# A blocked triangular inversion on TensorE: 128x128 products of every head, or pairs of 64x64 tiles with transposes

**Profile.** How to read it: one execution, slowest core, us unless ns; L and a number is a source line. 1 busy time by engine, 2 the same in 40 slices (tenths; PEclk the granted TensorE clock), 3 DMA queues, 4 the chain that set the end, 5 groups by cost and what they waited for, 6 DMA issues and landing times. The chain is left out here.

```text
span 3007.5 us, 39147 instructions
## 1 busy us (share of the span) xinstructions
PE 2864.0 (95%) x15691; PEld 2254.1 (75%) x15691; DVE 1885.2 (63%) x2262; ACT 1452.1 (48%) x1868; POOL 37.0 (1%) x41
## 2 busy tenths in 40 slices
PE   7999899999999999999999999999889999899898
PEld 5799789788677777777777767648777777757897
DVE  4565464556888888888888852325555443445675
ACT  4221244445666767667677643212443332443554
POOL 0000000000200000000000000000000000000000
PEclk9999799999999999999999999999899999999899
DMA  5400365664999999999999987320022222200352
GB/s 183 140 1 1 127 238 183 226 226 147 390 353 346 360 350 361 351 348 359 354 357 351 364 336 149 98 98 1 15 79 92 91 95 87 85 35 29 127 184 111
DMA packets 105504, 588.79 MB, mean 196 GB/s; under 512 B 31264, under 2 KB 32336, under 8 KB 35952
## 3 DMA queue, kind: packets, MB, share of 16 engines
q1 hardware_dynamic: 104176, 584.43, 52.8%
q10 hardware_dynamic: 1152, 1.88, 0.2%
HBM read 585.20 MB, written 1.07 MB: 195 GB/s over the span
## 5 line engine op out<-in xcount | busy, mean ns | idle before, releaser
L2405 DVE TENSOR_TENSOR s_w_low<-weight_ring,s_w_high 128x2048 fp32r<-128x2048 f32 x336 | 759.8, 2290 | 109.2 <-ACT s_w_high L2345 104.8
L2345 ACT ACTIVATE s_w_high<-weight_ring 128x2048 fp32r<-128x2048 f32 x336 | 630.2, 1909 | 102.1 <-PE bank L2327 78.5
L2327 PE MATMUL bank<-s_w_high,s_tokens 128*96 128x512 f32 x1792 | 574.2, 396 | 1.6 <-DVE s_tokens L2419 1.6
L290 DVE TENSOR_TENSOR s_w_low<-weight_ring,s_w_high 128x1024 fp32r<-128x1024 f32 x254 | 308.9, 1222 | 219.8 <-ACT s_w_high L255 205.8
L255 ACT ACTIVATE s_w_high<-weight_ring 128x1024 fp32r<-128x1024 f32 x246 | 258.4, 1053 | 299.7 <-PE bank L719 272.4
L2327 PEld LDWEIGHTS bank<-s_w_high,s_tokens 128*96 128x96 f32 x1792 | 290.2, 162 | 125.4 <-DVE s_tokens L2419 1.7
L2327 PE MATMUL bank<-s_w_low,s_tokens 128*96 128x512 f32 x896 | 352.4, 393 | 0.0
L719 PE MATMUL bank<-s_x_high,s_w_low 128*128 128x256 f32 (+1 forms) x1056 | 340.5, 322 | 8.2 <-DVE s_w_low L290 8.2
L719 PE MATMUL bank<-s_x_low,s_w_high 128*128 128x256 f32 (+1 forms) x1056 | 339.1, 321 | 0.0
L719 PE MATMUL bank<-s_x_high,s_w_high 128*128 128x256 f32 (+1 forms) x1032 | 329.2, 319 | 0.0
L719 PEld LDWEIGHTS bank<-s_x_high,s_w_low 128*128 128x128 f32 x1056 | 204.2, 193 | 25.7 <-DVE s_w_low L290 12.0
(11 more groups left out here) (517 smaller groups left out, 4358.3 us busy)
## 6 DMA issues: line engine op xcount, KB each, us to landing
weight_ring<-moe_w SPq DMA_DIRECT2D x336, 1024.0 KB, 7.1
weight_ring<-ada_w SPq DMA_DIRECT2D x48, 1024.0 KB, 6.8
weight_ring<-ffn_up SPq DMA_DIRECT2D x44, 1024.0 KB, 4.8
weight_ring<-ffn_w_in SPq DMA_DIRECT2D x22, 1024.0 KB, 4.8
weight_ring<-ffn_down SPq DMA_DIRECT2D x22, 1024.0 KB, 4.7
weight_ring<-ffn_w_down SPq DMA_DIRECT2D x11, 1024.0 KB, 4.8
weight_ring<-w_rkv_cols SPq DMA_DIRECT2D x8, 1024.0 KB, 17.0
weight_ring<-moba_qk SPq DMA_DIRECT2D x8, 1024.0 KB, 13.5
```

The costliest lines, as they stand in the source:

```text
L290: K.nc.vector.tensor_tensor(self.lo[:, b, :], self.source(c, i), self.hi[:, b, :], ALU.subtract)\
L2327: last = nc.tensor.matmul(o, xs[:, e % 2, k, :], ws[:, b, c], start=(k == 0 and m == 0), stop=(k == KT - 1 and m == 2))
L2345: nc.scalar.activation(halves(whi, kind, n, i), raw(kind, n, i), ACT.Copy).then_inc(S["high"].h, 1)
L2405: V.tensor_tensor(halves(wlo, kind, n, i), raw(kind, n, i), halves(whi, kind, n, i), ALU.subtract)\
```

**Starting point.**

| | before |
|---|---|
| median of 3 runs | 2999.26 us |
| span of the profiled execution | 3007.5 us |
| TensorE products (PE) busy | 2864.0 us (95%) |
| weight loads (PEld) busy | 2254.1 us (75%) |
| VectorE (DVE) busy | 1885.2 us (63%) |
| ScalarE (ACT) busy | 1452.1 us (48%) |
| predicated copies of the levels (L1551), 120 from PSUM | 79.8 us, 723 ns each |

**Computes.**

```python
def step(S, inp):
    r_t, w_t, k_t, v_t, a_t, b_t = inp
    sa = jnp.einsum('bhvk,bhk->bhv', S, a_t)
    S = (S * w_t[:, :, None, :] + sa[..., None] * b_t[:, :, None, :]
         + v_t[..., None] * k_t[:, :, None, :])
    return S, jnp.einsum('bhvk,bhk->bhv', S, r_t)

S0 = jnp.zeros((bsz, H, N, N), jnp.float32)
_, y = lax.scan(step, S0, xs)
```

**Change tried.** In levels 1 to 5 each 128x128 product becomes two 64x64 products, on the upper left and the lower right block (`tiles`), issued so that upper and lower blocks of two groups alternate. Only the transposed inverse DT is multiplied; after its mask, TensorE transposes it (`flip`) and ScalarE copies the result whole into Dm. The W and D steps go by halves g of two groups, the D banks are 4 to 7 for the four groups, and VectorE does the masks of all four groups first and the drains and normalisation parts behind them. Level 0 and level 6 stay.

```diff
--- before.py
+++ after.py
@@ -75,7 +75,7 @@
             "mixed", "wide", "wide_read", "gate", "gate_read", "small", "kmod_made", "k_read", "summed", "floored",
             "rooted", "summed_g", "grown", "r_read", "bonus_in", "bonus_out", "x_read", "v_read")}
         self.wkv = {n: Sig(sem(f"wkv_{n}")) for n in (
-            "w_made", "w_kept", "d_made", "d_kept", "side_made", "side_kept", "eyes", "zeros", "norm_ask",
+            "w_made", "w_kept", "d_made", "d_kept", "flip_made", "flip_kept", "side_made", "side_kept", "eyes", "zeros", "norm_ask",
             "norm_root", "norm_loaded")}
         self.passing = {n: Sig(sem(f"passing_{n}")) for n in (
             "squared", "summed", "rooted", "renewed", "summed2", "squared2", "rooted2", "ready", "turned", "placed")}
@@ -1318,6 +1318,8 @@
     wc_at = lambda c, l, q: (S["w_kept"].h, 22 * c + 4 * (l - 1) + q + 1)
     dd_at = lambda c, l, q: (S["d_made"].h, 22 * c + 4 * (l - 1) + q + 1)
     dn_at = lambda c, l, q: (S["d_kept"].h, 26 * c + 4 * l + q + 1)
+    flip_at = lambda c, l, q: (S["flip_made"].h, 20 * c + 4 * (l - 1) + q + 1)
+    back_at = lambda c, l, q: (S["flip_kept"].h, 20 * c + 4 * (l - 1) + q + 1)
     side = lambda c, l: 6 * c + l
     made_at = lambda s, k: (S["side_made"].h, 2 * s + k + 1)
     kept_at = lambda s, k: (S["side_kept"].h, 2 * s + k + 1)
@@ -1377,6 +1379,25 @@
                         last = nc.tensor.matmul(o, Krow[:, j * P:(j + 1) * P], vr[:, 0, j * P:(j + 1) * P],
                                                 start=False, stop=True)
                 up(last, "side_made")
+
+            def tiles(lhsT, rhs, banks, q, sig):
+
+                def part(q, n, at):
+                    r, h = slice(at, at + 64), 4 * q + n
+                    return nc.tensor.matmul(K.ps[banks[q % 2]][r, n * P + at:n * P + at + 64], lhsT[r, h, r], rhs[r, h, r],
+                                            start=True, stop=True)
+
+                for upper, lower in ((q, q + 1), (q + 1, q)):
+                    for n in range(4):
+                        made = (part(upper, n, 0), part(lower, n, 64)) if upper == q else (part(lower, n, 64), part(upper, n, 0))
+                for last in made:
+                    up(last, sig)
+
+            def flip(DT, g):
+                for q in (2 * g, 2 * g + 1):
+                    for n in range(4):
+                        last = nc.tensor.transpose(K.ps[4 + q][:, n * P:(n + 1) * P], DT[:, 4 * q + n, :], K.ident[:, :])
+                    up(last, "flip_made")
 
             def filler(c, l, g):
                 if c == 0:
@@ -1416,32 +1437,22 @@
                         last = nc.tensor.transpose(K.ps[q][:, n * P:(n + 1) * P], G0[:, 4 * q + n, :], K.ident[:, :])
                     up(last, "w_made")
                 for l in range(1, 6):
-                    for q in range(4):
-                        pe.wait_ge(*dn_at(c, l - 1, q))
+                    for g in range(2):
+                        pe.wait_ge(*(back_at(c, l - 1, 2 * g + 1) if l > 1 else dn_at(c, 0, 2 * g + 1)))
                         if l > 1:
-                            pe.wait_ge(*kept_at(side(c, l - 1), q // 2))
-                        for n in range(4):
-                            h = 4 * q + n
-                            last = nc.tensor.matmul(K.ps[q][:, n * P:(n + 1) * P], G0[:, h, :], Dm[:, h, :],
-                                                    start=True, stop=True)
-                        up(last, "w_made")
-                    for q in range(4):
-                        pe.wait_ge(*wc_at(c, l, q))
-                        if q >= 2:
-                            pe.wait_ge(*dn_at(c, l, q - 2))
-                        o = 4 + q % 2 * 2
-                        for n in range(4):
-                            h = 4 * q + n
-                            nc.tensor.matmul(K.ps[o][:, n * P:(n + 1) * P], DT[:, h, :], Wm[:, h, :],
-                                             start=True, stop=True)
-                            last = nc.tensor.matmul(K.ps[o + 1][:, n * P:(n + 1) * P], Wm[:, h, :], DT[:, h, :],
-                                                    start=True, stop=True)
-                        up(last, "d_made")
-                        if q < 2:
-                            pe.wait_ge(*wc_at(c, l, 2 * q + 1))
-                            filler(c, l, q)
+                            pe.wait_ge(*kept_at(side(c, l - 1), g))
+                        tiles(G0, Dm, (2 * g, 2 * g + 1), 2 * g, "w_made")
+                    for g in range(2):
+                        pe.wait_ge(*wc_at(c, l, 2 * g + 1))
+                        tiles(Wm, DT, (4 + 2 * g, 5 + 2 * g), 2 * g, "d_made")
+                        if g:
+                            pe.wait_ge(*dn_at(c, l, 1))
+                            flip(DT, 0)
+                        filler(c, l, g)
+                    pe.wait_ge(*dn_at(c, l, 3))
+                    flip(DT, 1)
                 for g in range(2):
-                    pe.wait_ge(*dn_at(c, 5, 2 * g + 1))
+                    pe.wait_ge(*back_at(c, 5, 2 * g + 1))
                     pe.wait_ge(*kept_at(side(c, 5), 1))
                     for n in range(8):
                         h = 8 * g + n
@@ -1487,6 +1498,10 @@
                         if c and l == 5 and q == 1:
                             act.wait_ge(S["norm_ask"].h, 1)
                             up(nc.scalar.activation(small[:, 1, :], small[:, 1, :], ACT.Sqrt), "norm_root")
+                    for q in range(4):
+                        act.wait_ge(*flip_at(c, l, q))
+                        up(nc.scalar.activation(Dm[:, 4 * q:4 * q + 4, :].rearrange("p a t -> p (a t)"), K.ps[4 + q][:, :],
+                                                ACT.Copy), "flip_kept")
                     if c == 0 and l == 1:
                         up(nc.scalar.activation(DTs[1][:, :, :], eye, ACT.Copy), "eyes")
                 for g in range(2):
@@ -1625,20 +1640,16 @@
                     dve.wait_ge(*w_at(c, 0, q))
                     up(mask(Dm[:, t, :], level[:, 0, :], four(q)), "d_kept")
                 for l in range(1, 6):
-                    for q in range(4):
-                        dve.wait_ge(*dd_at(c, l, q))
-                        t, o = slice(4 * q, 4 * q + 4), 4 + q % 2 * 2
-                        mask(Dm[:, t, :], level[:, l, :], four(o))
-                        up(mask(DT[:, t, :], level[:, l, :], four(o + 1)), "d_kept")
-                        if q < 2:
-                            drain(c, l, q)
-                        elif c and l == 3:
-                            norm(0, q - 2)
-                            norm(0, q + 5)
-                        elif c and l == 4:
-                            norm(0, q)
-                        elif c and l == 5:
-                            norm(0, q + 2)
+                    for g in range(2):
+                        for q in (2 * g, 2 * g + 1):
+                            dve.wait_ge(*dd_at(c, l, q))
+                            t = slice(4 * q, 4 * q + 4)
+                            up(mask(DT[:, t, :], level[:, l, :], four(4 + q)), "d_kept")
+                    for g in range(2):
+                        drain(c, l, g)
+                    if c and l >= 3:
+                        for n in {3: (0, 7, 1, 8), 4: (2, 3), 5: (4, 5)}[l]:
+                            norm(0, n)
                 drain(c, 6, 1)
                 for g in range(2):
                     dve.wait_ge(*dd_at(c, 6, g))
```

**Estimate beforehand.** TensorE was taken as the limit: a level of about 11.2 us falls to 7.1, saving 40 us over ten levels; 13 us return as waits, leaving about 27 us saved and 2,972 us, range 2,956 to 2,992.

**After the run.** Run time went down by 1.5%.

The kernel after the change takes 2962.69 us (median of 4 runs, 2960.08 to 2965.48) against 3001.41 us before (4 runs, 2999.21 to 3005.34). The ratio is 0.9849 with a 95% interval of 0.9831 to 0.9866, which is 40 to 51 us; the two medians are 38.7 us apart, a little less than that. So the change made the kernel faster by 1.3 to 1.7%, more than the 27 us that were forecast and inside the forecast range.

The account below looks back on a forecast made before the run.

Parts of the forecast that it names:

- a new wait: In each level, ScalarE copies eight banks at 0.60 us, and some of the saving comes back as waits.
- pairs on different rows of the array overlap: In the levels' tiles, work on different rows overlaps as in the gram products: 0.073 us a record instead of 0.117.
- a tile record costs 0.040 us: In the levels, 64x64 records cost 0.065 us times ratio 0.62, so 0.040 us each and 5.2 us a level.
- a little over 1 us a level, 13 us in all, comes back as waits: In the ten levels, ScalarE's copies, the dependent chain and VectorE's lumped work return a little over 1 us a level, 13 in all.
- what is saved in the stage is saved at the end: Nothing else runs beside the inversion stage, so its saving reaches the kernel's end: about 27 us.
- the clock could fall in the levels: In the ten levels, TensorE loses the full clock through small tiles or gaps: each 7 us longer, kernel about 3,040 us.
- the transposes (2.05 us a level instead of 1.97): In each level after the change, sixteen transposes on TensorE were priced at 1.97 us.

**Why the forecast held in direction and was too small in size.**

**The main cause.** In the ten inversion levels TensorE was the limit, and the change cut its work in a level from 10.7 us (48 products of 128x128 at 0.223 us, two records each) to 6.3 us (64 products of 64x64, which are 128 records at 0.033 us, and 16 transposes in 2.05 us with their gaps), without letting another engine become the limit. With the side work (2.2 us, unchanged), gaps and waits a level went from 13.29 to 8.72 us, the ten levels lost 41.7 us and the whole stage 47.2 us, where the spans of the two profiled executions differ by 47.3 us.

**The two parts need each other.** With the transposes but full 128x128 products the kernel took 2983.4 us, ratio 0.9915 to before; with the tiles but no transposes 3002.54 us, ratio 0.9981; with both 2962.69 us, ratio 0.9849. The tiles alone gain so little because VectorE must then mask both inverses, eight masked copies of about 0.7 us a level that TensorE waits for 3.4 us a level; with the copies into the plain inverse left out of that run the ratio fell to 0.9888 and the waits to about 1 us. Of the 38.4 us by which the span with the tiles alone is longer than with both parts, 24.1 lie in the levels and 12.8 in the work between the chunks and behind the levels, which ran at half clock for longer. The transposes do two things at once: they replace 16 products of two records by 16 of one, and they move the plain inverse's copies from VectorE to ScalarE, which had 2.24 us busy of 14 before and 6.94 after. The forecast counted the first and saw in the second only a new wait. The Trainium skill, "TensorEngine Tiling (Array Packing)", section "PSUM Bottleneck", warns that tiling speeds up TensorE but not the evacuation of PSUM and advises to use both ScalarE and VectorE for it; the 3.4 us of waits without and the 0.24 us with ScalarE's share agree.

**Step: pairs on different rows of the array overlap.** Right. Alternating, the records of a level took 4.25 us; the same records with all upper blocks first took 6.67 us, and the kernel 2977.6 instead of 2962.69 us. The Trainium skill, "TensorE: Matmul & The Clock Gate", section "The mechanism", says that a weight load overlaps a running product only when it is for another row group; the trace fits that, 0.033 against 0.052 us a record by order alone. The blocks that alternate differ in rows and in columns; the side work's gram products share all columns and alternate rows alone, and a pair of them starts every 0.11 us, the time of one full record (0.112 us), which speaks for the rows, but no run isolates it.

**Step: a tile record costs 0.040 us.** This was 0.065 us, a record of level 6 on one quadrant, times 0.62, the ratio by which the side work's gram products gain from alternating between upper and lower rows. Right idea, but the main mis-sized term: it measured 0.033 to 0.034 us, 4.25 us a level instead of 5.2, so the forecast lacked 9 us over the ten levels. Both factors were block times divided by the number of records, with the start and the end of the block in them. Inside a block, level 6's records start 0.058 us apart and alternating tiles 0.029 us each, and for the gram products, a pair every 0.11 us, the ratio to a full record is one half too. What the block's ends cost comes on top once a block, about 0.15 us.

**Step: a little over 1 us a level, 13 us in all, comes back as waits.** The mis-sized term on the other side. An ordinary level has one wait of 0.24 us for ScalarE's copy of W. In all ten levels TensorE was idle for 7.6 us, where it was for 1.2 us before, so about 6 us were new, half of the estimate. Of the 7.6 us, 2.6 are at the start of the two chunks, where VectorE masks level 0, 2.0 are before level 6, which waits for VectorE's last work and ScalarE's last copies out of the transposes, and 1.5 come once where ScalarE sets the second chunk's buffer to the identity just when its copies of W are due; the rest are six waits of 0.24 us. Elsewhere the side work stands between product and mask and between mask and transpose, and the trace has no wait for VectorE there.

**Step: what is saved in the stage is saved at the end.** Right: outside the stage the two profiled executions agree (3007.5 - 199.4 and 2960.2 - 152.1 are both 2808.1 us).

**Step: the clock could fall in the levels.** It did not: the levels ran at a granted clock of 1.00. It fell behind them, as in the kernel before, but in the trace after it fell later, and the untouched work behind the levels took 27.5 us at a mean clock of 0.75 instead of 34.6 us at 0.61. These 7 us were in no term of the forecast, they are luck as far as the forecast goes, and no run isolates them. The danger was real, though: with the tiles alone, where TensorE waited 1.6 to 1.8 us twice a level, the clock fell for a moment inside the first chunk's levels (mean 0.97) and then between the chunks, behind a wait of 2.87 us.

Together: 27 us forecast, 9 for the tiles and about 7 for the waits, less 1 for the transposes (2.05 us a level instead of 1.97), make 42 us, and the levels lost 41.7 us. 7 us at the end come on top in the traces, and 1.5 us are lost ahead of the levels. The medians of the timed runs differ by 38.7 us and the interval of the ratio says 40 to 51 us; how much of the 7 us at the end each run has stays open.

**What to carry to other kernels.**

When block-diagonal matrices are multiplied, issue the blocks as products that alternate between opposite quadrants of the array; the same blocks issued one half after the other cost 1.6 times as much here. Price them by the distance between starts inside a block of such products, and add the cost of each change from one kind of product to another (0.15 us here), which a price averaged over a short block hides. Before counting TensorE's saving, add up what the next engine has to copy out for each block of products: here the tiles alone moved the limit to VectorE and gained 0.2%, and they paid once half of those copies were off VectorE. An inverse and its transpose need one product and one transpose, where a transpose took half a float32 product (0.108 against 0.223 us).

**What the runs showed of the hardware.**

- At full clock, 64x64 float32 records on one quadrant start 0.058 us apart. Alternating between opposite quadrants, two of them start in that time, 0.029 us each: in the same 1.74 us 64 records were under way instead of 32.
- Where a run of 16 records on one quadrant is followed by one on the opposite quadrant, the two overlap at the seam: 32 records took 1.83 us instead of 2.01.
- A change from 64x64 tiles to 128x128 transposes or to gram products costs about 0.15 us: 32 alternating records take 1.08 us to the next start and 64 take 2.01 us, so 32 more add only 0.93 us.
- Transposes follow the granted clock: 16 took 1.97 us at full and 3.67 us at half clock.
